# Attention values requested by groups of head pairs, and the sample's rows computed beside the fourth tile

## The diff under test

There are two parts. Values: the buffer of values holds 8 units of 1040 bytes a partition; one unit is the 512 rows of one tile for one pair of heads. Before, each pair of heads was loaded with one request, together with its queries. Now the buffer takes a group of 8, 4, 2 or 2 pairs in the first four query tiles and single pairs after that (64 requests become 43), and the request for a group is put into the queue while the group before it is at its first pair (at its last pair where the next group belongs to the next query tile). Sample: its dense steps go beside the fourth tile instead of the last one, with their ten panels, and its final scaling and store follow at the end of that tile. The fourth tile's attention blocks are spread over 285 instead of 250 us of planned matmuls. Hunks that only replace the tile's number are left out.

```diff
@@ -28,6 +28,7 @@
 NR = 12
 NTMP = 6
 LA = 2
+WITH_SAMPLE = 3
 
 
 class Blank:
@@ -162,10 +163,10 @@
 def tile_panels(t):
     p = [n for n in WEIGHT_PANELS if n[0] not in ('up', 'dn')]
     p += [('qk', i) for i in range(4)]
-    if t == NT - 1:
+    if t == WITH_SAMPLE:
         p += [('qm', i) for i in range(4)] + [('sk', 0), ('sv', 0)]
     p += [('vo', i) for i in range(4)]
-    if t == NT - 1:
+    if t == WITH_SAMPLE:
         p += [('om', i) for i in range(4)]
     return p + [n for n in WEIGHT_PANELS if n[0] in ('up', 'dn')]
 
@@ -181,6 +182,11 @@
 def blocks_to(t):
 
     return 64 * t * (t + 1) // 2
+
+
+PAIRS_OF = (8, 4, 2, 2, 1, 1, 1, 1)
+VALUE_GROUPS = [(t, p0) for t in range(NT) for p0 in range(0, 8, PAIRS_OF[t])]
+GROUP_NO = {(t, p0 + j): v for v, (t, p0) in enumerate(VALUE_GROUPS) for j in range(PAIRS_OF[t])}
 
 
 class Attention:
@@ -201,13 +207,18 @@
             t, pr, hh, kb = self.blocks[n]
             g = (t * 8 + pr) * 2 + hh
             if n == 0:
-                out += [('load keys', 0), ('load pair', 0), ('load keys', 1), ('load keys', 2), ('load pair', 1)]
+                out += [('load keys', 0), ('load pair', 0), ('load values', 0), ('load keys', 1), ('load keys', 2),
+                        ('load pair', 1)]
             out.append(('score', n, t, pr, hh, kb, max(0, kb - 4 * t) * 128))
             if kb == 3:
                 if g >= 1 and g + 2 < 128:
                     out.append(('load keys', g + 2))
                 if hh == 0 and g >= 2 and g // 2 + 1 < 64:
                     out.append(('load pair', g // 2 + 1))
+                v = GROUP_NO[t, pr]
+                if hh == 0 and v + 1 < len(VALUE_GROUPS):
+                    if pr == (VALUE_GROUPS[v][1] if VALUE_GROUPS[v + 1][0] == t else 7):
+                        out.append(('load values', v + 1))
         if LA <= n < len(self.blocks) + LA:
             m = n - LA
             t, pr, hh, kb = self.blocks[m]
@@ -480,10 +491,10 @@
 
     goals = [900, 1140, 1370, 1600, 1820, 2040, 2250, 2306]
     for t in range(NT):
-        ks = ('p', 's') if t == NT - 1 else ('p',)
+        ks = ('p', 's') if t == WITH_SAMPLE else ('p',)
         pend['t'] = t
-        P.rate = max(0.1, (goals[t] - P.att.n - (0 if t == 0 else 12)) / 250.0)
-        if t == NT - 1:
+        P.rate = max(0.1, (goals[t] - P.att.n - (0 if t == 0 else 12)) / (285.0 if t == WITH_SAMPLE else 250.0))
+        if t == WITH_SAMPLE:
             P.add(('load sample rows',))
         cv = 0
 
@@ -670,13 +681,16 @@
             done((t, 'dn', 2 * i), cb)
             done((t, 'dn', 2 * i + 1), cb)
         last_m = m3['p']
-    for k in 'ps':
-        final_scale(k, m3[k])
-    for k in 'ps':
-        for c in range(8):
-            P.add(('final', NT - 1, k, 512 if k == 'p' else 64, m3[k], c))
-            if c % 4 == 3 and (k == 'p' or c == 7):
-                P.add(('store y', NT - 1, k, c // 4))
+        if t == WITH_SAMPLE:
+            final_scale('s', m3['s'])
+            for c in range(8):
+                P.add(('final', t, 's', 64, m3['s'], c))
+            P.add(('store y', t, 's', 1))
+    final_scale('p', m3['p'])
+    for c in range(8):
+        P.add(('final', NT - 1, 'p', 512, m3['p'], c))
+        if c % 4 == 3:
+            P.add(('store y', NT - 1, 'p', c // 4))
     P.add(('store conv',))
     return P.steps
 
@@ -895,13 +909,15 @@
                 elif kind == 'weigh':
                     _, n, t, pr, hh, kb, c0, last = st
                     g, u = (t * 8 + pr) * 2 + hh, t * 8 + pr
-                    L.wait_ge('values', u)
+                    v = GROUP_NO[t, pr]
+                    unit = kb // 4 * PAIRS_OF[t] + pr - VALUE_GROUPS[v][1]
+                    L.wait_ge('values', v)
                     L.wait_ge('exp', n)
                     if kb == 0 and g >= 2:
                         L.wait_ge('a free', g - 2)
                     for qs in range(c0 // 128, 4):
                         L.matmul(psA[g % 2][:, qs * 65:qs * 65 + 65], PT[n % 4][:, qs * 128:(qs + 1) * 128],
-                                 Vb[u % 2][:, kb // 4, hh, kb % 4, :], kb == 0 and qs == 0, last, skip_group_check=True)
+                                 Vb[v % 2][:, unit, hh, kb % 4, :], kb == 0 and qs == 0, last, skip_group_check=True)
                     L.then_inc('pe_weigh', ('weigh mm', n))
                     if last:
                         L.same(('weighed', g), ('weigh mm', n))
...
@@ -1886,12 +1902,17 @@
                         L.dma(Qb[u % 2][64 + 16 * b:80 + 16 * b, :, :],
                               qr[t, 2 * b:2 * b + 2].rearrange("i (r h) c -> h r i c", h=8)[pr])
                         L.lands('qa%d' % (u % 2), ('queries', u))
-                    if u >= 2:
-                        L.wait_ge('weighed', 2 * (u - 2) + 1)
+                elif kind == 'load values':
+                    v = st[1]
+                    t, p0 = VALUE_GROUPS[v]
+                    m = PAIRS_OF[t]
+                    if v >= 2:
+                        t2, p2 = VALUE_GROUPS[v - 2]
+                        L.wait_ge('weighed', 2 * (t2 * 8 + p2 + PAIRS_OF[t2] - 1) + 1)
                     L.wait_ge('v stored', t)
-                    L.dma(Vb[u % 2][:, 0:t + 1].rearrange("p k h s c -> p k (h s c)"),
-                          vs[0:t + 1].rearrange("k p x -> p k x")[:, :, pr * 520:(pr + 1) * 520])
-                    L.lands('va%d' % (u % 2), ('values', u))
+                    L.dma(Vb[v % 2][:, 0:(t + 1) * m].rearrange("p (k j) h s c -> p k (j h s c)", j=m),
+                          vs[0:t + 1].rearrange("k p x -> p k x")[:, :, p0 * 520:(p0 + m) * 520])
+                    L.lands('va%d' % (v % 2), ('values', v))
                 elif kind == 'sample loads':
                     L.wait_ge('qn stored', 's')
                     L.wait_ge('kn stored', 7)
...
```

More of the change, by code:

```diff
@@ L1127, in pe_program @@
                     L.wait_ge('panel', pan)
-                    L.wait_ge('h1', 7, 's', 7)
+                    L.wait_ge('h1', WITH_SAMPLE, 's', 7)
                     group(c, TS, panel(pan), i % 2, H['s'])
@@ L1142, in pe_program @@
                     L.wait_ge('panel', pan)
-                    L.wait_ge('pm', 7, 's', h)
+                    L.wait_ge('pm', WITH_SAMPLE, 's', h)
                     take(c)
@@ L1410, in act_program @@
                                  AF.Exp, scale=MEM_SCALE)
-                    L.then_inc('act_exp', ('pm', 7, 's', h), ('c free', c))
+                    L.then_inc('act_exp', ('pm', WITH_SAMPLE, 's', h), ('c free', c))
                 elif kind == 'up' and st[-1] == 8:
@@ L1962, in sp_program @@
                     for k in 'ps':
-                        L.wait_ge('halo kept', 7, k, 7)
+                        L.wait_ge('halo kept', WITH_SAMPLE if k == 's' else NT - 1, k, 7)
                         L.dma(nconv_p if k == 'p' else nconv_s, HALO[k][:].rearrange("p a b -> p (a b)"))
```

## The program it belongs to

```python
def layer(x, ...):                        # x: (4096 or 64, 1024) of one core
    n = rms_norm(x, g_mix)
    u, gate_b, gate_c, cq, ckv_raw, kr_raw, a_conv, a_mla = split_in(n @ w_in)
    y_sc, new_buf = short_conv(gate_c * u, conv_buf, w_conv)
    y_a = (gate_b * y_sc) @ w_conv_out
    q = ...                               # 16 heads of 64 + 32 (rotary)
    k, v = mla_keys_values(...)           # 16 heads, from 256 latents
    o = blocked_attend(q, k, v, k_pos)    # prompt: softmax, causal by chunks of 64
    y_b = o @ w_mla_out
    x = x + (sigmoid(a_conv) * y_a + sigmoid(a_mla) * y_b) @ w_mix_out
    x = x + memory_attend(rms_norm(x, g_mem_q), mem_k, mem_v, w_qm, w_om)
    hm = rms_norm(x, g_mlp)
    x = x + square(relu(hm @ w_up)) @ w_down      # 1024 -> 4096 -> 1024
# y = rms_norm(x, g_final), for both groups of rows
```

## The kernel as it stood

| what | value |
| --- | --- |
| time, median of 3 runs (lowest to highest) | 3623.23 us (3614.08 to 4113.82) |
| the profiled execution: time | 3604.02 us |
| its span on the slowest core (all cores) | 3602.5 us (3567.8 to 3602.5) |
| TensorE (PE) matmuls busy | 3269.9 us, 91% |
| ScalarE (ACT) busy | 1869.3 us, 52% |
| VectorE (DVE) busy | 1101.6 us, 31% |
| GpSimd (POOL) busy | 747.0 us, 21% |
| DMA packets, bytes | 206603, 584.38 MB |
| granted clock of TensorE, mean of a core | 0.963 to 0.970 |

### Its profile

One profiled execution on the slowest core, in us unless ns is written; L12 is line 12 of the kernel. 1 busy time (PEld: TensorE's weight loads), 2 busy tenths in 40 slices (PEclk: granted clock), 3 DMA queues, 4 the chain that ended last, 5 costly groups with the idle time before them and its releaser, 6 DMA issues.

```text
span 3602.5 us, 60527 instructions; the slowest of 8 cores (3567.8 to 3602.5 us)
## 1 busy us (share of the span) xinstructions
PE 3269.9 (91%) x23733; PEld 1638.4 (45%) x23733; DVE 1101.6 (31%) x1952; ACT 1869.3 (52%) x3695; POOL 747.0 (21%) x845
## 2 busy tenths in 40 slices
PE   6766788787999999999999999999999999998998
PEld 2333334463444444554455445444444444444444
DVE  4533344232231223132213322241323133213352
ACT  3455566564565546555645564565456455534231
POOL 2211121100122212212220132022112211320233
PEclk9888898898999999999999999999999999999999
DMA  8877777979665694464455444544554464433341
GB/s 193 187 164 167 175 173 165 189 164 241 182 154 154 139 251 142 144 208 160 122 160 189 154 146 148 194 143 144 197 168 133 139 201 152 145 121 115 131 168 68
DMA packets 206603, 584.38 MB, mean 162 GB/s; under 512 B 23996, under 2 KB 103036, under 8 KB 195396
## 3 DMA queue, kind: packets, MB, share of 16 engines
q1 hardware_dynamic: 163008, 440.14, 39.9%
q0 software_dynamic: 6352, 52.45, 10.1%
q10 hardware_dynamic: 36960, 87.92, 7.3%
HBM read 558.26 MB, written 113.40 MB: 186 GB/s over the span
## 4 chain that ended last, share of the span: by engine, by line
PE 77%; DMA 8%; ACT 6%; DVE 5%; issue 2%; ACTq 2%; SPq 1%; POOL 0%; DVEq 0%; POOLq 0%
PE psD L119 60%; PE psS L119 10%; PE psA L119 7%; ACT PT L122 3%; DMA Qb<-qr 2%; ACTq L146 1%; DMA wr<-wsc 1%; DMA Kb<-kn 1%; DVE tmp L131 1%; DMA Vb<-vs 1%; SPq L146 1%; ACT tmp L122 1%; ACT rs L122 1%; DMA w_lat<-wlat 1%; DMA osc<-OT 1%
## 5 line engine op out<-in xcount | busy, mean ns | idle before, releaser
L122 ACT ACTIVATE PT<-psS 128x512 bf16<-128x512 f32 (+3 forms) x2304 | 1177.9, 564 | 717.8 <-PE psS L119 534.0
L119 PE MATMUL psD<-hid,wr 128*128 128x512 bf16 x4096 | 964.1, 381 | 8.1 <-DMA hid<-osc 3.6
L119 PE MATMUL psS<-Qb,Kb 96*128 96x512 bf16 (+4 forms) x2304 | 807.6, 370 | 42.3 <-DMA Kb<-kn 22.4
L119 PEld LDWEIGHTS psA<-Vb,PT 128*128 128x128 bf16 x8448 | 513.8, 99 | 575.3 <-ACT PT L122 203.9
L119 PE MATMUL psA<-Vb,PT 128*128 128x65 bf16 x8448 | 640.4, 195 | 144.4 <-ACT PT L122 103.4
L119 PE MATMUL psD<-nT,wr 128*128 128x512 bf16 x2560 | 613.4, 384 | 28.0 <-DMA wr<-wsc 16.0
L119 PE MATMUL psD<-h,wr 128*128 128x512 bf16 x2560 | 601.2, 380 | 1.2 <-DVE xc L137 0.7
L119 PEld LDWEIGHTS psD<-hid,wr 128*128 128x128 bf16 x4096 | 372.2, 98 | 403.8 <-issue 10.7
L122 ACT ACTIVATE tmp<-psD 128x512 f32<-128x512 f32 x464 | 252.9, 558 | 410.4 <-PE psD L119 401.5
L119 PEld LDWEIGHTS psD<-nT,wr 128*128 128x128 bf16 x2560 | 231.5, 99 | 266.4 <-issue 26.8
L119 PEld LDWEIGHTS psD<-h,wr 128*128 128x128 bf16 x2560 | 231.0, 98 | 237.5 <-issue 1.4
(11 more groups left out here) (149 smaller groups left out, 2239.6 us busy)
## 6 DMA issues: line engine op xcount, KB each, us to landing
wr<-wsc SPq DMA_DIRECT2D x586, 512.0 KB, 4.6
wsc<-wpan POOLq DMA_DIRECT2D x74, 512.0 KB, 11.7
xc<-x_p SPq DMA_DIRECT2D x16, 1024.0 KB, 10.2
y_p<-xc ACTq DMA_DIRECT2D x16, 1024.0 KB, 7.1
xa<-x_p ACTq DMA_DIRECT2D x28, 512.0 KB, 13.7
vs<-vt ACTq DMA_DIRECT2D x8, 1040.0 KB, 5.7
Vb<-vs SPq DMA_DIRECT2D x8, 1040.0 KB, 8.9
nsc<-nT ACTq DMA_DIRECT2D x8, 1024.0 KB, 15.7
```

Source lines behind the costliest of these rows:

```text
L119: return self.issue(self.eng.matmul(out, lhsT=lhsT, rhs=rhs, start=start, stop=stop, **k))
L122: return self.issue(self.eng.activation(out=out, in_=in_, func=func, bias=bias, scale=scale))
```

## Timing with the edit

The kernel needs nearly the same time, 0.27% less.

The change made the kernel slightly faster: 3611.58 us median of 20 runs against 3622.57 us, a ratio of 0.9973 with a 95% interval of 0.9962 to 0.9983, so 10 us, between 6 and 14. The prediction said 3602 us, 21 us less than before; its sign was right and its size double.

What follows compares the result with a forecast made beforehand. Matmuls were taken to bound the kernel nearly everywhere the change acts, leaving idle time to win: 8 + 10 + 2 - 3 = 17 us, from 3623 to about 3606, lowered to 3602 us, 8 times in 10 between 3570 and 3628.

Steps and rivals of the forecast that it cites:

- They are moved, not removed.: Sample's matmuls, moved to the fourth tile, were to cost about what they cost in the last tile; only idle time won.
- The last tile: I count a third, 10 us: Last tile, 3170 to 3450 us: TensorE stood still 13.6 and 17.1 us; a third, 10 us, was to go.
- less 3 us in the fourth: Fourth tile: some 3 us lost, as ten panels more must come through a ring that the keys' loads share.
- The tail: 2 us go.: Behind the last matmul: sample's last add, square and eight scalings (0.28, 0.26, 1.57 us) leave; 2 us were to go.
- Values: I take 8 us off.: First four query tiles: of TensorE's 32.1 us of waits for values, 8 us were to go, part merely changing name.
- The last 4 us: Total lowered from about 3606 to 3602 us because the profiled execution of before took 3604 us.
- The other side: Fourth tile: waits for panels and free banks cost 20 us more than saved, values' waits become keys'; near 3640 us.

## Afterwards

### Why the prediction was right or wrong

The sign was right, the size twice too large: 21 us were forecast and 10 came (0.9973, interval 0.9962 to 0.9983). The main cause of the measured gain is the sample's move: cutting the traces at the tiles' first matmuls, it is worth 6.1 us in the change and 6.5 us with the move done alone. The interval of the total leaves 0 to 8 us, 4 by difference, for the values, and no run shows them: with the values grouped alone the ratio was 0.9986, interval 0.9965 to 1.0007.

Four steps of the sum failed, and one erred to the other side. The tiles behind the moved sample stood in it at nothing and cost 7.7 us; the values stood at 8 us and have 4 left by difference; the tail stood at 2 us and brought 0.6; another 4 us were taken off without a ground. Against that the last tile and the fourth together saved 13.2 us and not 7. From 21 us that makes the 10 that came.

**"They are moved, not removed."** Right. The last tile lost 72.0 us, of them 25.4 idle and, by half of 12.0 us at the lower clock, 6 of slower matmuls; that leaves 40.6 us of work. The fourth tile gained 58.8 us, of them 13.8 idle and 3.9 of slower matmuls (half of 7.7); that leaves 41.1.

**"The last tile: I count a third, 10 us", less 3 us in the fourth.** The reading was right, that the last tile's idle time is the sample's in part, and both sizes were too small. Its idle time fell by 25.4 us of 32.2, and the fourth tile's rose by 13.8, from 4.9 to 18.7. Attention fills only a part of what the short groups leave: with no attention block behind the fourth tile's gates its idle time was 24.5 us, so the blocks there fill 6 us. Another 8 us or so of the difference are waits of the last tile: 7.9 us in its convolutions against 2.2 in the fourth, and 2.2 us, in one core 3.6, for the last attention output. Their cause stays open. They are gone from the last tile when the sample leaves it, and it had fewer attention blocks among its convolutions, 10 in the first 60 us against 35, which no run varied by itself. The 3 us were to be waits for panels; there were none in the fourth tile.

**What the prediction left out: the tiles behind.** This is the largest term that failed. 7.7 us of the 13.2 that these two tiles save are given back in tiles 5, 6 and 7 (2.9, 4.1 and 0.7 us), whose dense steps the change does not touch but whose attention blocks fell elsewhere between them. With the sample's move alone these tiles took the same times, so it is the move that does it. In tile 6, 4.1 us: one more wait of 1.8 us for the turned output, and 3.4 us more at the lower clock, which cost half of that, 1.7 us. With two numbers of the plan altered, so that the blocks stand where they stood, the tile took 331.1 and 330.7 us in two executions, against 334.9 with the change and 330.8 before. The same two numbers gave 1.9 us back in tile 5 and cost 0.8 us in tile 7 and 2.6 in the fourth, so that tiles 4 to 7 together gained 2.3 us; only for tile 6 is the placing of the blocks shown to be the cause.

**"The tail: 2 us go."** Nearly nothing did: from the last matmul with a weight panel to the end it took 18.6 us where it had taken 19.2. From the end of GpSimd's sum of squares to ScalarE's next step took 0.62 us before (3587.61 to 3588.23), with the sample's add and square on the chain, and 0.75 us after (3598.15 to 3598.90), with the prompt's own matmul of 0.60 us in their place, which before had run beside them; the eight scalings stood beside the prompt's last store, which ends the kernel in both. Taking pieces off a chain gave no gain here, where another chain of about the same length ran next to them.

**"Values: I take 8 us off."** TensorE did wait less for values, 12.5 us less a core over all traces, but 8 us more for queries; and the grouping costs something at the start. Up to the fourth tile, the part in which the values' waits lie, no gain is to be seen: two traces with the old requests took 1877.2 and 1889.0 us, and three with grouped ones, in which the clock kept to the same two levels, 1877.4, 1880.5 and 1885.1 (the first two with single pairs in the first query tile). Two things were missed. First, another transfer landed later. In a core of the kernel before TensorE waited 8.5 us for values, asked for at 171 us and landed at 188, and then 14.9 us for queries, asked for at 177 and landed at 206; in the change the first of these waits is gone, and the second lasts 15.6 us, until 211. The next values, asked for at 180 us, had landed at 208, with the queries. The windows of that core, before and then after (us, PE busy, clock, DMA share, GB/s), say why:

```profile
176.00:206.00 30.00, 6.77 (x48) 0.63 0.96 166
```

```profile
180.00:211.00 31.00, 7.61 (x56) 0.65 0.96 139
```

The DMA engines were busy for 96% of this stretch, the largest share of the bytes (2.5 of 5.0 MB before) being weight panels in GpSimd's queue, which alone held the engines for 66% of the time. The last piece of the queries, 32 KB asked for at 177.5 us, landed at 206.1. Taking one of the attention's transfers out of this stretch did not help, since the others still came through the same engines. The Trainium skill (DMA: Bandwidth & Descriptors, Issuing engines are not separate DMA queues) says that transfers started by the scalar, sync or gpsimd engine "will ultimately run on the same 16 DMA engines and interleave with each other"; the trace agrees, with SyncE's request of 32 KB taking 28.7 us among GpSimd's and ScalarE's.

Second, the group of eight is a 1 MB request made just when attention begins, ahead of the second head's keys. The timeline of that core after, where TensorE waits for it and then for the keys behind it:

```profile
114.50 0.38 PE L120 MATMUL psA<-Vb,PT 128*128 128x65 bf16 x4 [9.64 <-DMA Vb<-vs]
119.35 0.61 PE L120 MATMUL psS<-Qb,Kb 100*128 100x512 bf16 x1 [4.21 <-DMA Kb<-kn]
```

Before, the same two matmuls in this core:

```profile
110.83 0.40 PE L119 MATMUL psA<-Vb,PT 128*128 128x65 bf16 x4 [7.24 <-ACT PT L122]
...
111.97 0.61 PE L119 MATMUL psS<-Qb,Kb 100*128 100x512 bf16 x1 [0.41 <-DMA Kb<-kn]
```

It stood still there too, 7.2 us, until the exponentials and the values of one pair were there, but hardly for the keys: 7.7 us for both against 13.9 with the group of eight. The stretch between the stores of the second and third tile's rows took 60.4 to 63.3 us in the four executions with the group of eight, 56.2 and 55.8 with single pairs there, and 56.1 and 57.6 with the requests of before: 5 us, lost at once.

**The last 4 us.** The sum gave 3606 us, and the forecast was lowered to 3602 because one profiled execution had taken 3604. That has no ground: the kernel before has its median at 3622.57 us over 20 runs, and one execution below it says nothing of what the change takes off. The terms themselves said 17 us.

**The other side**, 3640 us through waits for panels and banks in the fourth tile, did not come. None of its waits there is on a panel.

### What to carry to other kernels

When a wait on one transfer is to be taken away, look first whether others, asked for in the same stretch of a full DMA, land at the same moment: then the wait changes its name, and only the last landing counts. Work moved to another stage still has to be done, and what the move wins is the difference of the idle time of the two places; cut both traces at the same events and read both. Where a plan interleaves two streams, a shift of a few steps moves the collisions in stages that nobody touched: here two numbers of the plan were worth 3.8 us in one tile and 2.3 us over four, beside the 10 us of the change.

### What the runs showed of the hardware

Short waits cost more than their length. In the sixth tile the granted clock fell after a wait of 3.1 us for the exponentials (0.57 in the mean over 4 us), and again after two waits of 0.74 and 1.84 us close together (0.66 over 5 us), in every core of the change. It does not fall after every such wait: in one of eight cores of the kernel before it stayed at 1.00 through the same wait of 3.06 us in the fifth tile. While it is low, matmuls take twice as long: in one core with the sample's move alone a matmul of 512 columns took 427 ns from start to start at the low level and 216 ns at the high one. The two levels are 1.2 and 2.4 GHz. The Trainium skill (TensorE: Matmul & The Clock Gate, Part 1) puts it that "the default state is throttled, and activity releases the throttle"; the trace agrees, the clock being low after TensorE stood still and back at 1.00 in the next 20 us shown, of which it was busy 19.3. Over the last tile it was low for 17.5 us with the sample and for 5.5 us without.

The sample's small matmuls, 64 columns wide, cost little more than their width says: some 41 us of work remain for them in either place once idle time and clock are taken out. With the sample's move alone, in one core, 400 of the 416 that read the sample's hidden buffer had the next matmul start within 40 ns, in the median after 29 ns, where it was 216 ns for 512 columns: an eighth of the columns for 13% of the time. All 416 took 20.0 us from start to start, 48 ns each in the mean, because the other 16 end a group or have a wait behind them; the idle time alone is 5.0 us of it.
